# Attention units that carry both heads of a pair, values three units behind scores, and cached K loaded transposed, in a hybrid decoder layer on eight cores

**Profile.** The page is one execution under the profiler, slowest core; times in us unless marked ns, Lnnn a source line. Parts: engine busy times, 40 slices in busy tenths (PEclk is TensorE's granted clock), DMA queues, the critical chain, the costliest instruction groups (busy, mean ns, idle before and its releaser), DMA issues.

```text
span 1176.3 us, 20697 instructions; the slowest of 8 cores (1156.2 to 1176.3 us)
## 1 busy us (share of the span) xinstructions
PE 1027.6 (87%) x6872; PEld 593.4 (50%) x6872; DVE 558.6 (47%) x915; ACT 456.5 (39%) x791; POOL 292.0 (25%) x304
## 2 busy tenths in 40 slices
PE   1679998999998989888999789889887896989996
PEld 1344444555454433345654477667665674634442
DVE  2575215555566600685147655555555453413333
ACT  2353223454553223443122355555644445622111
POOL 1133102212246610222034333344244222000000
PEclk9989998999999999998999899999989898999998
DMA  9985122344442499007919547989898869123431
GB/s 223 212 197 88 41 92 91 104 142 141 132 151 77 85 182 184 4 1 110 173 31 119 67 64 108 154 133 154 144 129 119 118 103 167 26 103 143 159 137 71
DMA packets 134950, 137.63 MB, mean 117 GB/s; under 512 B 42928, under 2 KB 122032, under 8 KB 129424
## 3 DMA queue, kind: packets, MB, share of 16 engines
q0 software_dynamic: 74320, 55.50, 36.1%
q1 hardware_dynamic: 60528, 80.82, 22.8%
HBM read 165.18 MB, written 26.54 MB: 163 GB/s over the span
## 4 chain that ended last, share of the span: by engine, by line
PE 67%; DMA 13%; DVE 8%; issue 6%; ACT 5%; POOL 1%; DVEq 0%; SPq 0%; ACTq 0%; POOLq 0%
PE ps L606 32%; PE ps L740 11%; PE ps L679 6%; PE ps L652 5%; DMA arena<-w_in 5%; PE ps L604 5%; DMA arena<-vscr 3%; PE ps L668 3%; DMA vscr<-arena 2%; PE ps L590 2%; DMA arena<-ck 1%; PE ps L616 1%; ACT arena L838 1%; DVE arena L934 1%; PE ps L689 1%
## 5 line engine op out<-in xcount | busy, mean ns | idle before, releaser
L606 PE MATMUL ps<-arena 128*128 128x512 bf16 (+1 forms) x2176 | 497.6, 386 | 33.9 <-DMA arena<-w_in 11.1
L606 PEld LDWEIGHTS ps<-arena 128*128 128x128 bf16 (+1 forms) x2176 | 210.4, 99 | 285.3 <-issue 56.5
L1119 POOL TENSOR_TENSOR arena<-arena 128x512 f32<-128x512 f32 (+1 forms) x68 | 101.9, 1499 | 305.6 <-ACT arena L782 305.5
L679 PE MATMUL ps<-arena 128*128 128x344 bf16 (+1 forms) x768 | 150.7, 326 | 8.1 <-DVE arena L1024 8.1
L838 ACT ACTIVATE arena<-ps 128x512 bf16<-128x512 f32 x160 | 94.5, 593 | 131.8 <-PE ps L652 131.3
L740 PE MATMUL ps<-arena 128*128 128x512 bf16 (+1 forms) x576 | 126.2, 382 | 4.3 <-DVE arena L1061 4.3
L1016 DVE TENSOR_TENSOR arena<-arena 128x512 bf16<-128x512 bf16 x160 | 76.8, 481 | 108.9 <-ACT arena L838 108.4
L920 DVE TENSOR_TENSOR arena<-arena 128x256 f32<-128x256 f32 (+1 forms) x68 | 70.3, 1034 | 120.3 <-ACT arena L782 117.9
L652 PE MATMUL ps<-arena 128*128 128x64 bf16 (+2 forms) x592 | 104.3, 306 | 4.1 <-DVE arena L992 3.3
L668 PE MATMUL ps<-arena 128*128 128x128 bf16 (+2 forms) x736 | 86.1, 263 | 23.2 <-DMA arena<-vscr 14.2
L679 PEld LDWEIGHTS ps<-arena 128*128 128x128 bf16 x768 | 80.4, 105 | 38.0 <-issue 10.8
(11 more groups left out here) (108 smaller groups left out, 985.9 us busy)
## 6 DMA issues: line engine op xcount, KB each, us to landing
arena<-w_in POOLq DMA_DIRECT2D x10, 2048.0 KB, 24.6
arena<-x_halo SPq DMA_DIRECT2D x16, 1024.0 KB, 8.0
arena<-x_own SPq DMA_DIRECT2D x16, 1024.0 KB, 5.7
vscr<-arena SPq DMA_DIRECT2D x48, 192.0 KB, 1.9
arena<-w_in POOLq DMA_DIRECT2D x8, 1024.0 KB, 15.8
arena<-ck POOLq DMA_DIRECT2D x32, 256.0 KB, 7.8
arena<-cv POOLq DMA_DIRECT2D x32, 256.0 KB, 10.7
y_own<-arena SPq DMA_DIRECT2D x8, 1024.0 KB, 4.8
```

The source lines that it names most:

```text
L606: ins = E.matmul(out=nbank(k)[0:nt, :], lhsT=xnT[:, j, t0:t0 + nt], rhs=W[:, j, :], start=(j == 0), stop=(j == 15))
L679: ins = E.matmul(out=gbank(g), lhsT=WG[w % 3][:, j, cs:cs + 128], rhs=xnT[:, j, t0:t0 + nt], start=(j == 0), stop=(j == 15))
L1119: E.tensor_tensor(out=rt_.rearrange("p (h f) -> p h f", h=8)[0:nt], in0=raw_.rearrange("p (h f) -> p h f", h=8)[0:nt], in1=C, op=ALU.mult) ...
```

**Timings so far.**

| what | value |
|---|---|
| time, median of 3 | 1182.88 us (1173.35 to 1186.43) |
| the profiled execution, its time | 1177.84 us |
| its span on the slowest core | 1176.3 us (cores 1156.2 to 1176.3) |
| TensorE matmul busy | 1027.6 us, 87% |
| VectorE, ScalarE, GpSimd busy | 558.6, 456.5, 292.0 us |
| chain that ended last | TensorE 67%, DMA 13%, VectorE 8%, issue 6%, ScalarE 5% |

**Task.**

```python
z = _rms_norm(x, norm_g) @ w_in                    # 2048 -> 7168
q, k, v, ga, u, vc, gb = jnp.split(z, SPLITS, axis=-1)
q, k = _rope(q, pos), _rope(k, pos)                # 16 heads x 64
# prompt: keys at distances 0, d, 2d, .. window
for window, d in ((128, 1), (512, 4), (2048, 16)):
    s = jnp.einsum('brnqhk,brnshk->brnhqs', qb, kcat) * scale
    p, lse = _softmax_lse(s, mask)
    o = jnp.einsum('brnhqs,brnshk->brnqhk', p, vcat)
oa = _combine(outs, lses)
# samples: the same patterns over cache_k, cache_v (2048 past rows per sequence) and the new rows
oc = u * (masked_lower_triangular(w_s) @ vc + b_s)  # chunks of 128 positions
y = x + concat([oa * silu(ga), oc * silu(gb)]) @ w_out
return _rms_norm(y, final_g)
```

**Change tried.** A unit now has both heads of a pair: its score matmuls write the columns of two heads behind one load of K weights, so that a unit covers half as many keys and queries as before for each of two heads; there are still 160 units of 512 columns, 20 for each of 8 pairs. `XY` takes four banks, is copied out by ScalarE (one head) and VectorE (the other), and logarithm, reciprocal and scaling come once per pair, the scaling on VectorE in place of GpSimd. The values follow three units behind the scores, with four probability buffers. The scores of the samples take a turn in the two banks of the units; their results go to whichever of the two gate banks isn't in use. The gate's first product is an event of its own (`GY`). The cached K rows are cast into DRAM scratch (`kscr`) during the projection, and from there loaded transposed by a DMA on the SyncE queue; TensorE's transposes and VectorE's copies of them are gone. The loads of V for the next pair are issued after units 3, 11 and 19 of the pair before.

```diff
-            ev.append(('PV', u - 2))
+        if u >= 3:
+            ev.append(('PV', u - 3))
...
                     for kt, qs, c, nq in unit_scores(u):
-                        ins = E.matmul(out=ps_unit(u)[:, c:c + nq], lhsT=KT[:, hp, kt], rhs=QZ[:, e, qs], start=True, stop=True)
+                        ins = E.matmul(out=ps_unit(u)[:, c:c + 2 * nq].rearrange("p (e q) -> p e q", e=2), lhsT=KT[:, hp, kt], rhs=QZ[hp % 2][:, :, qs], start=True, stop=True)
...
-            if i < 2:
-                return [(sl(8 * i + s, 128, 16), sl(8 * i + s, 64, 16), 64 * s, 64) for s in range(8)]
+            if i < 4:
+                return [(sl(4 * i + s, 128, 16), sl(4 * i + s, 64, 16), 128 * s, 64) for s in range(4)]
...
-                        ins = E.matmul(out=XY[:, oc], lhsT=Vt[:, vt, 64 * e:64 * e + 128], rhs=PTf[u % 3][:, pc], start=(u % 10 == 0 and n < 2), stop=False, skip_group_check=True)
+                    for e in range(2):
+                        for n, (vt, pc, oc) in enumerate(unit_values(u, e)):
+                            ins = E.matmul(out=XY[:, e, oc], lhsT=Vt[:, vt, 64 * e:64 * e + 128], rhs=PTf[u % 4][:, pc], start=(u % 20 == 0 and n < 2), stop=False, skip_group_check=True)
...
-                        ins = E.transpose(out=pkt[:, m, :], in_=Kc[qi % 2][:, m, 128 * sub:128 * sub + 128], identity=ident)
-                    ins.then_inc(s_strs, 1)
...
-                    E.tensor_copy(out=KTc[it % 2], in_=pkt).then_inc(s_ktc, 1)
...
+        def load_cache_kt(E, qi):
+            cs = slice(256 * (qi // 4), 256 * (qi // 4) + 256)
+            E.dma_start_transpose(out=KTq[qi % 2], in_=kscr[qi % 4, :, cs]).then_inc(s_kc[qi % 2], 16)
+
+        def cast_cache(E, b, part):
+            if part == 0:
+                E.dma_start(out=kscr[b, 0:512, :].rearrange("(r i) c -> r i c", r=4), in_=ck[b, 1536:2048, :].rearrange("(i r) c -> r i c", r=4)).then_inc(s_pck, 16)
+            else:
+                E.dma_start(out=kscr[b, 512:1024, :].rearrange("(r i) c -> r i c", r=4), in_=ck[b].rearrange("(i r) c -> r i c", r=16)[0:4]).then_inc(s_pck, 16)
...
+            for ev in ORDERA:
+                if ev[0] == 'PV' and ev[1] < 140 and ev[1] % 20 in (3, 11, 19):
+                    E.wait_ge(s_pv, ev[1] + 1)
+                    load_v(E, ev[1] // 20 + 1, ev[1] % 20 // 8)
+                elif ev[0] == 'CL':
+                    E.wait_ge(s_qk, SLOT_OF['SQ', 2 * ev[1] - 3] + 1)
+                    load_cache_kt(E, ev[1])
```

More of the change, by code:

```diff
@@ L144, in order_p @@
                 ev.append(('W', q))
+        if FIRST_MID <= k and (k - FIRST_MID) % 6 == 0 and (k - FIRST_MID) // 6 < 8:
+            ev.append(('PC', (k - FIRST_MID) // 6))
         if k == LAST_OF_P[7] + 4:
@@ L183, in order_a @@
 def order_a():
[L185 to L189, removed]
     chunks = [(g, j) for g in range(NG - 3) for j in range(16)]
-    ev, pos, gpos, late = [], 2, 0, []
+    ev, gpos, late, made = [], 0, [], 0
+    ns, np_, su, ngy = 0, 0, [], 0
     for u in range(160):
-        h, i = u // 10, u % 10
+        h, i = u // 20, u % 20
+        if h < 7 and i == 10:
+            ev.append(('QZ', h + 1))
         ev.append(('QK', u))
+        if ns < 32 and u >= 4 + 4.65 * ns and ns - np_ < 2:
+            ev.append(('SQ', ns))
+            su.append(u)
+            ns += 1
+        if made < len(late) and late[made][0] <= u:
+            ev.append(('GY', late[made][1]))
+            made += 1
+            ngy += 1
         n = len(chunks) * (u + 1) // 160
@@ L216, in order_a @@
[L216 to L220, removed]
+        if u >= 3:
+            ev.append(('PV', u - 3))
+        if np_ < ns and u >= su[np_] + 3 and 2 <= gpos % 16 <= 11 and ngy >= gpos // 16:
+            ev.append(('SP', np_, gpos // 16))
+            np_ += 1
+            if np_ % 2 == 0 and np_ // 2 + 1 < 16:
+                ev.append(('CL', np_ // 2 + 1))
+            if np_ == 32:
+                ev.append(('WO', 8))
@@ L221, in order_a @@
+        if h >= 1 and i == 2:
+            ev.append(('XC', h - 1))
+        if h >= 1 and i in (3, 4, 5):
+            ev.append(('FIN', h - 1, i - 3))
+        if h >= 1 and i in (6, 7):
+            ev.append(('FM', h - 1, i - 6))
+        if late and made and u >= late[0][0] + (3 if GTILES[late[0][1]][0] == 'a' else 0):
+            ev.append(('GM', late.pop(0)[1]))
+            made -= 1
+        if h >= 1 and i == 4:
+            ev.append(('WO', h - 1))
         if gpos >= 16 * (GPIECE_LAST[5] + 1) and ('WO', 9) not in ev:
@@ L222, in order_a @@
             ev.append(('WO', 9))
-    ev += [('PV', 158), ('PV', 159), ('XC', 15)]
-    ev += [('GM', g) for (_, g) in late]
+    ev += [('PV', 157), ('PV', 158), ('PV', 159), ('XC', 7)]
+    ev += [('GY', g) for _, g in late[made:]]
+    ev += [('GM', g) for _, g in late]
     for g in range(NG - 3, NG):
-        ev += [('G', g, 0, 16), ('GE', g)]
+        ev += [('G', g, 0, 16), ('GE', g), ('GY', g)]
         if g == NG - 3:
-            ev.append(('FIN', 15))
+            ev += [('FIN', 7, part) for part in range(3)] + [('FM', 7, e) for e in range(2)]
@@ L229, in order_a @@
     ev += [('GM', g) for g in range(NG - 3, NG)]
-    assert pos == len(ss), (pos, len(ss))
+    assert np_ == 32, np_
+    order = [e[0] + str(e[1]) for e in ev if e[0] in ('GE', 'GY', 'GM')]
+    assert all(order.index('GY%d' % g) < order.index('GE%d' % (g + 1)) for g in range(NG - 1))
+    closed = {e[1]: n for n, e in enumerate(ev) if e[0] == 'FM'}
+    assert all(closed[GTILES[e[1]][1]] < n for n, e in enumerate(ev) if e[0] == 'GM' and GTILES[e[1]][0] == 'a')
+    assert all(order.index('GM%d' % g) < order.index('GY%d' % (g + 3)) for g in range(NG - 3))
@@ L231, in order_a @@
     return ev
 ORDERA = order_a()
+SLOTS = [(e[0], e[1]) for e in ORDERA if e[0] in ('QK', 'SQ')]
+SLOT_OF = {e: n for n, e in enumerate(SLOTS)}
+SP_TILE = {e[1]: e[2] for e in ORDERA if e[0] == 'SP'}
+SP_BEFORE = {g: max([it for it in SP_TILE if SP_TILE[it] < g], default=None) for g in range(NG)}
 def build_program():
@@ L350, in build_program @@
         SGs = A.bf(8 * 16).rearrange("p (h t) -> p h t", h=8)
+        PTs = [A.bf(72).rearrange("p (m q) -> p m q", m=9) for _ in range(2)]
+        PTsum = [A.f32(16) for _ in range(2)]
+        rDs = [A.f32(16) for _ in range(2)]
+        os_ = [A.f32(16) for _ in range(2)]
         assert A.p <= ln_mark
@@ L355, in build_program @@
         A.p = s3_mark
-        PTf = [A.bf(512) for _ in range(3)]
-        QZ = A.bf(2 * 1024).rearrange("p (e t) -> p e t", e=2)
-        KTc = [A.bf(8 * 128).rearrange("p (m c) -> p m c", m=8) for _ in range(2)]
+        PTf = [A.bf(512) for _ in range(4)]
+        QZ = [A.bf(2 * 1024).rearrange("p (e t) -> p e t", e=2) for _ in range(2)]
         rD = A.f32(1024)
[L360 to L365, removed]
+        gx = A.f32(352)
+        gy = [A.bf(352) for _ in range(3)]
         assert A.p <= wm_mark
@@ L398, in wo_rows @@
             return [r[:, 0:1024], r[:, 1024:2048]]
[L400 to L404, removed]
+        XY = ps[:, 0:2048].rearrange("p (e t) -> p e t", e=2)
         s_const = sem("const_in")
@@ L558, in unit_scores @@
[L558 to L570, removed]
+            i = u % 20
@@ new lines, in unit_scores @@
+            if i < 4:
+                return [(sl(4 * i + s, 128, 16), sl(4 * i + s, 64, 16), 128 * s, 64) for s in range(4)]
+            if i == 4:
+                return [(slice(1920, 2048), slice(0, 128), 0, 128), (slice(2944, 3072), slice(896, 1024), 256, 128)]
+            if i < 12:
+                m = i - 5
+                return [(slice(2048 + 128 * m, 2176 + 128 * m), slice(128 * m, 128 * m + 256), 0, 256)]
+            r = i % 4
+            if i < 16:
+                return [(sl(2048 + r, 128, 4), sl(r, 256, 4), 0, 256)]
@@ new lines, in unit_scores, with unit_values @@
+            return [(sl(2560 + r, 128, 4), sl(512 + r, 128, 4), 0, 128), (sl(1536 + r, 128, 4), sl(r, 128, 4), 256, 128)]
+        def unit_values(u, e):
+            i = u % 20
+            if i < 4:
+                return [(4 * i + s, slice(128 * s + 64 * e, 128 * s + 64 * e + 64), sl((s % 2) * 512 + (4 * i + s) // 2, 64, 8)) for s in range(4)]
+            if i == 4:
+                return [(v, sl(c + 128 * e + par, 64, 2), slice(512 * par + o, 512 * par + o + 64)) for (v, c, o) in ((16, 0, 0), (24, 256, 448)) for par in range(2)]
+            if i < 12:
+                m = i - 5
+                return [(17 + m, sl(256 * e + par, 128, 2), slice(512 * par + 64 * m, 512 * par + 64 * m + 128)) for par in range(2)]
+            r = i % 4
@@ L681, in tensor_program @@
                         ins.then_inc(s_g, 1)
[L682 to L688, removed]
-                        ins = E.transpose(out=pkt[:, m, :], in_=Kc[qi % 2][:, m, 128 * sub:128 * sub + 128], identity=ident)
-                    ins.then_inc(s_strs, 1)
-                elif ev[0] == 'SS' and ev[2] == 2:
+                elif ev[0] == 'SQ':
@@ L692, in tensor_program @@
```

(169 more changed lines are left out.)

140 lines of the change are left out of this document (60 added, 80 removed).

**Forecast.** TensorE's own stream was taken to pace the attention stage; 40 us from that stream and 25 us of waits off 1,183 us, less a little for shared banks, gave 1,120 us, range 1,080 to 1,180.

**After the run.** Slower: a run takes 0.68% more time than it did.

The changed kernel takes 1184.22 us, the one before 1174.33 us (medians of 20 runs each; the 20 of before take in the three of the table above). The ratio is 1.0068, with a 95% interval of 1.0045 to 1.0092: slower by 0.7%, where 1,120 us had been forecast. The span of the profiled execution is 1180.8 us.

What follows compares the result with a forecast made beforehand.

Steps and rivals of the forecast that it cites:

- Samples and gates now sharing banks: a little.: Attention stage: samples and gates sharing banks would take only a little off the predicted gain; no figure was given.
- 25 us come from the waits.: TensorE's attention-stage waits, such as for cached K and V: 25 us of roughly 60 would go.
- The third unit of distance: Values in the attention stage: a third unit of distance covers delays of exponential and mask, within the 25 us of waits.
- Half of the score matmuls, 17 us: Strided 64-column score matmuls: 128 of 256 stay, twice as wide; about 17 of 34 us go if weights bind.
- 5 for the wider ones: Wider score matmuls in the attention stage keep their columns and give little, perhaps 5 us.
- 20 us of transposes.: TensorE's stream in the attention stage: 32 sets of eight transposes, 0.61 us a set, go, about 20 us.
- The casts run where the DMA engines are 0.2 to 0.5 busy.: Casts of cached K into scratch run where the DMA engines are 0.2 to 0.5 busy; no cost was given.
- The other side: Sixteen 512 KB transposed loads at 25 us each take 400 us, giving about 1,215 us; slower by over 1% had 0.13.

**Why the prediction was wrong.**

**The main cause.** The changed kernel is 0.7% slower (1184.2 for 1174.3 us) because its attention stage gained nothing, 366 us for 365, and its projection lost 5 us. The stage gained nothing because TensorE now stands still for 47 us in it. The gate matmuls fill two PSUM banks in turn, a tile of 16 matmuls each; the value step of the sampled tokens (their probabilities times the cached V) writes to the bank that the tile before has just filled, and has to wait until VectorE's gate product has read it. With that step moved later in the gate tile, and nothing else changed, the wait was 10 us, the stage 329 us, and the kernel took 1152.8 us, 1.6% less than the kernel before. The forecast of 1,120 us would have been missed by 33 us even so; and its sum started from 1,183 us, the median of three runs, where 20 runs gave 1174.3.

**"Samples and gates now sharing banks: a little."** This is the step that failed most: the term measured 47 us of TensorE's time. The prediction named the sharing and gave it almost no time, without pricing how long a tile stays in the shared bank. The trace of the kernel before had the numbers (start, length, engine, line, operation; a tile's three activations, then the exponential and the mask of a unit, 512 columns of scores, then the gate product):

```profile
771.75 0.46 ACT L857 ACTIVATE arena<-ps 128x352 f32<-128x352 f32 x1
...
772.30 0.50 ACT L859 ACTIVATE arena<-arena 128x352 f32<-128x352 f32 x1
772.88 0.50 ACT L861 ACTIVATE arena<-arena 128x352 f32<-128x352 f32 x1
...
773.54 0.60 ACT L838 ACTIVATE arena<-ps 128x512 bf16<-128x512 f32 x1
...
774.24 0.42 DVE L1016 TENSOR_TENSOR arena<-arena 128x512 bf16<-128x512 bf16 x1
774.58 0.52 DVE L1024 TENSOR_TENSOR arena<-ps,arena 128x352 bf16<-128x352 f32 x1
```

From the first activation to the end of the product that is 3.4 us, against 2.3 us of the stage per unit. Ahead of the change TensorE waited for this product only where a new gate tile started in the same bank, with a whole tile between, and it cost 8 us in all (waiter, releaser, total, times, longest):

```profile
PE ps L679 <- DVE arena L1024: 7.8, 8, 2.5
```

Now the product is asked for one unit after the tile ends.

**"25 us come from the waits."** The waits that were named did go: those for V, 3 to 15 us by core, for cached K and for its copies, come to at most 0.9 us on any core of the changed kernel. But the idle time of the stage is no smaller, 55 us before and 60 us after (medians of the eight cores, the stage's length less TensorE's busy time), since the new wait took their place; but for it 12 us were left. The third unit of distance between scores and values had little to cover: before, values waited 2 to 4 us by core for the mask in the whole stage.

**"Half of the score matmuls, 17 us", and 5 for the wider ones.** Wrong: the prediction supposed that the weights and their stepped reading set the price, and it lies in the step of the columns; the trace of before couldn't tell the two apart, for both had the same step there. Reading every sixteenth query column cost about the same per column with 64 and with 128 of them behind one weight load, 124 and 240 ns (start to start). All the scores of the stage took 77 us before and 77 after. With neighbouring columns in the same matmuls, and the weights still read with a step of 16, they took 84 ns; the scores fell to 57 us, the stage to 353, and the one run took 1169.2 us. The Trainium skill, SBUF — State Buffer, section "Door 1: The DMA port swizzle", says that reads which leave a 16-byte line at each element pay for it, so that a step of up to 8 bf16 elements is free. A step of 16 lies beyond that, and the runs agree as to columns, 240 for 84 ns. No run shows the limit itself.

**"20 us of transposes."** Right in kind: 17 us of TensorE's transposes of cached K left its stream (summed from the timeline of before). Most of it went to the clock. The gate and value matmuls, the same in number and shape, took 187 us before and 201 after, at a granted clock in the stage of 0.94 and 0.89 (medians of the eight cores). Here is the stage on a core before, on one of the changed kernel, and on one with the sample step later (stretch, length, busy time of the engines, then granted clock, share of the DMA engines, GB/s):

```profile
667.00:1034.00 367.00, 310.71 (x2992) 241.80 (x2992) 192.94 (x465) 198.16 (x369) 112.96 (x176) 0.94 0.79 121
```

```profile
669.00:1035.00 366.00, 306.44 (x2440) 202.44 (x2440) 166.17 (x459) 194.31 (x369) 53.27 (x116) 0.89 0.73 120
```

```profile
670.00:998.00 328.00, 284.11 (x2440) 191.50 (x2440) 164.34 (x459) 193.55 (x369) 52.85 (x116) 0.95 0.93 134
```

In the changed kernel the clock falls behind the stalls at the samples' value step: 14 to 18 of the 18 to 23 falls of the stage, by core, begin within 3 us of one. One of them: TensorE was busy 0.40 us of the 2 us from 788 us on, and then

```profile
788.00:790.00 2.00, 0.40 (x12) 0.25 (x9) 0.85 (x2) 0.71 (x2) 0.00 (x0) 1.00 0.80 107
790.00:792.00 2.00, 2.00 (x18) 1.24 (x15) 0.48 (x3) 0.60 (x1) 0.37 (x2) 0.94 0.67 105
792.00:794.00 2.00, 2.00 (x17) 1.19 (x16) 0.47 (x2) 0.72 (x2) 1.17 (x1) 0.50 0.43 105
```

the grant (third column from the end) went from 1.00 to 0.50, the lower of its two levels (1.2 for 2.4 GHz). TensorE spent 44 us of the stage at that level before, 79 in the changed kernel, and 36 with the sample step later (medians of the cores), where the gates and values took 182 us. So the wait costs more than itself. Of the 37 us by which the stage got shorter with the later step, 16 are idle time (60 to 44 us: the wait lost 38, and 16 of waits for the transposed loads came up) and 21 are busy time (306 to 285 us), 19 of them in the gates and values. On the whole kernel's time the later step gave back 30 us by the medians, and 27 us by the two ratios to the kernel before (1.0068 and 0.9836).

**"The casts run where the DMA engines are 0.2 to 0.5 busy."** They did, and weren't free: a store of V that the casts slowed to 18 us held up ScalarE, and that TensorE, for 7.2 us. With two casts of the cached K in place of eight the kernel took 1173.6 us, 9 us less than the changed kernel and nearly the time of the kernel before; the attention stage stayed at 365 us.

**The other side, as forecast,** was the transposed load at 25 us a piece. It didn't decide the outcome: a load took 8 to 10 us to land in the stage (medians of the cores), and TensorE waited at most 0.9 us for them on any core. It does become the next cost once the stage is shorter: 4 to 19 us of waits by core in the run with the later step, with 11 to 16 us to land and the DMA engines 0.91 to 1.01 busy.

What stays open: whether the savings of the later step and of fewer casts add up; whether the clock would have stayed up with the wait in place, since both moved together in every run; and what the kernel takes with the samples' results in a bank of their own, which wasn't tried.

**What to carry to other kernels.**

When a buffer is shared between two streams, price the time from its last write to its last read through all the queues between, and place the second user behind that, not behind the event's place in the program's order. A stall on TensorE's one list of work delays everything that follows it, and its clock may fall afterwards. Before halving a count of matmuls, find out whether weights or columns set their price: here twice the columns with a step of 16 took about twice the time, 240 for 124 ns.

**What the runs showed of the hardware that was not expected.**

A matmul whose moving columns lie 16 bf16 elements apart took 1.9 ns a column (240 ns for 128), and 0.66 ns with neighbouring columns (84 ns), with the step of the weights left as it was. Short stalls of TensorE were followed by the lower clock: with 31 stalls of 1.5 us in the mean the stage had 79 us at the lower level, with ten stalls at the same place 36. A transposed load of 1,024 by 256 bf16, 512 KB, landed in 8 to 10 us (medians of the cores) with the DMA engines 0.73 to 0.79 busy, and in 11 to 16 us with them 0.91 to 1.01 busy; whether the busier engines are the reason wasn't tested. With background casts of 1 MB from DRAM to DRAM, 30.6 us to land, one 256 KB store on every core took 17.4 to 18.2 us; with two casts in place of eight none took over 11.7.
